# Norms between blocks in two halves of the tokens, with GpSimd adding squares

**Trace summary.** One profiled execution on the slowest core, in us unless ns is written; L12 is line 12 of the kernel. 1 busy time (PEld: TensorE's weight loads), 2 busy tenths in 40 slices (PEclk: granted clock), 3 DMA queues, 4 the chain that ended last, 5 costly groups with the idle time before them and its releaser, 6 DMA issues.

```text
span 2514.8 us, 30384 instructions
## 1 busy us (share of the span) xinstructions
PE 2475.8 (98%) x11796; PEld 1968.6 (78%) x11796; DVE 1330.1 (53%) x1735; ACT 933.7 (37%) x1361; POOL 277.0 (11%) x203
## 2 busy tenths in 40 slices
PE   9999999999999999999999999999999999999998
PEld 7866788887876778888788888877777678888886
DVE  7764642333966463243543437769984476344322
ACT  4344532323434453232332235522235554322321
POOL 1201000001110100000111123300000231111101
PEclk9999999999999999999999999999999999999999
DMA  4401222222230222222222235633342043222232
GB/s 161 147 34 68 84 100 87 97 100 101 76 126 34 84 84 101 96 88 101 84 100 96 88 109 176 214 142 120 132 155 72 26 172 122 101 100 93 76 103 80
DMA packets 46183, 259.54 MB, mean 103 GB/s; under 512 B 5440, under 2 KB 5952, under 8 KB 23168
## 3 DMA queue, kind: packets, MB, share of 16 engines
q1 hardware_dynamic: 44224, 249.47, 28.3%
q0 software_dynamic: 640, 5.51, 0.6%
q10 hardware_dynamic: 1216, 3.15, 0.4%
HBM read 240.27 MB, written 16.78 MB: 102 GB/s over the span
## 4 chain that ended last, share of the span: by engine, by line
PE 89%; DVE 5%; ACT 4%; issue 2%; DMA 0%; POOL 0%; SPq 0%; DVEq 0%; ACTq 0%
PE gemm L445 78%; ACT w_hi L374 1%; PE gemm L657 1%; PE gemm L658 1%; PE gemm L666 1%; DVE x_sb L618 1%; PE score L1805 1%; PE score L869 1%; PE turned L880 1%; DVE w_lo L383 1%; DVE out_sb L554 1%; PE mixed L1815 1%; PE gemm L1912 1%; PE mixed L892 1%; PE turned L1875 1%
## 5 line engine op out<-in xcount | busy, mean ns | idle before, releaser
L383 DVE TENSOR_TENSOR w_lo<-w_raw,w_hi 128x2048 fp32r<-128x2048 f32 (+2 forms) x207 | 439.2, 2122 | 519.8 <-ACT w_hi L374 519.4
L445 PE MATMUL gemm<-h_hi,w_hi 128*128 128x512 f32 x1776 | 704.8, 397 | 0.8 <-ACT u_sb L2067 0.5
L445 PE MATMUL gemm<-h_hi,w_lo 128*128 128x512 f32 x1776 | 692.8, 390 | 0.0
L445 PE MATMUL gemm<-h_lo,w_hi 128*128 128x512 f32 x1776 | 692.0, 390 | 0.0
L374 ACT ACTIVATE w_hi<-w_raw 128x2048 fp32r<-128x2048 f32 (+3 forms) x217 | 381.9, 1760 | 359.8 <-PE gemm L445 327.4
L445 PEld LDWEIGHTS gemm<-h_hi,w_hi 128*128 128x128 f32 x1776 | 335.1, 189 | 81.8 <-issue 10.3
L445 PEld LDWEIGHTS gemm<-h_hi,w_lo 128*128 128x128 f32 x1776 | 333.6, 188 | 71.0
L445 PEld LDWEIGHTS gemm<-h_lo,w_hi 128*128 128x128 f32 x1776 | 334.3, 188 | 66.5 <-issue 1.0
L445 PE MATMUL gemm<-f_hi,w_hi 128*128 128x512 f32 x512 | 199.2, 389 | 0.0
L445 PE MATMUL gemm<-f_lo,w_hi 128*128 128x512 f32 x512 | 199.2, 389 | 0.0
L445 PE MATMUL gemm<-f_hi,w_lo 128*128 128x512 f32 x512 | 199.2, 389 | 0.0
(11 more groups left out here) (416 smaller groups left out, 3473.7 us busy)
## 6 DMA issues: line engine op xcount, KB each, us to landing
w_raw<-in_w SPq DMA_DIRECT2D x171, 1024.0 KB, 4.7
w_raw<-in_w SPq DMA_DIRECT2D x16, 768.0 KB, 4.0
w_raw<-in_w SPq DMA_DIRECT2D x16, 640.0 KB, 3.7
w_raw<-in_w SPq DMA_DIRECT2D x18, 512.0 KB, 3.5
trig_kept<-made SPq DMA_DIRECT2D x16, 512.0 KB, 5.8
trig<-trig_kept SPq DMA_DIRECT2D x16, 512.0 KB, 6.4
bias_t<-in_att_bias SPq DMA_DIRECT2D x2, 1536.0 KB, 9.5
decay_t<-in_c_decay SPq DMA_DIRECT2D x2, 1536.0 KB, 8.8
```

Source lines behind the costliest of these rows:

```text
L383: dve.tensor_tensor(w_lo[:, b.slot, 0:size], w_raw[:, b.slot, 0:size], w_hi[:, b.slot, 0:size].bitcast(F32), ALU.subtract).then_inc(S["w_r ...
L445: mm = pe.matmul(dst, lhs, rhs, start=b.first and k == 0 and j == 0, stop=b.last and k == b.kt - 1 and j == 2)
```

**Starting point.**

- time, median of 3: 2517.69 us
- span of the profiled execution: 2514.8 us
- PE (TensorE) busy: 2475.8 us, 98%
- DVE (VectorE) busy: 1330.1 us, 53%
- ACT (ScalarE) busy: 933.7 us, 37%
- POOL (GpSimd) busy: 277.0 us, 11%
- granted TensorE clock: 9 or more tenths in all 40 slices

**Task.**

```python
def hybrid_layer(...):
    h = rms_norm(x, g_mix_pre)
    u = h @ w_in
    ...
    mix = jnp.concatenate([y_att, y_conv, y_ret], axis=-1) @ w_out
    x = x + rms_norm(mix, g_mix_post)
    h = rms_norm(x, g_mlp_pre)
    f = jnp.square(jax.nn.relu(h @ w_up)) @ w_down
    return x + rms_norm(f, g_mlp_post)
```

**Patch.** At the four joints the tokens are taken in two halves of 256. The last block's products are made for the first half of the tokens and then for the second, in two banks, so that a bank holds one half of the tokens for both tiles of features. The post norm's sum, root, scaling and addition, the split of `x_sb`, the opening's products, the pre norm's sum and root and the evacuation are all done by half. The clock-keeping matmuls on constants (`keep_clock`) at the joints are dropped. GpSimd makes the remainders of one weight block at each joint and adds the squares of the pre norm, both of which VectorE did; VectorE handles tiles in pairs where it adds. `norm_turn` moves from the opening into the block behind it. The core of the diff:

```diff
+        HALF_OPENING = [
+            [(0, 0), (0, 1), (0, 2), (0, 3), "post", (1, 0), (1, 1), (1, 2), (1, 3),
+             (0, 4), (1, 4), (0, 5), (1, 5), (0, 6), (1, 6), (0, 7), (1, 7)],
+            [(0, 0), (0, 1), (1, 0), "first", (0, 2), (0, 3), (1, 1), (0, 4), (0, 5), (0, 6), (0, 7),
+             (1, 2), (1, 3), (1, 4), "second", (1, 5), (1, 6), (1, 7)]]
...
+        def post_total(pe, p, e):
+            pe.wait_ge(S["half_added"], 11 * p + 5)
+            pe.wait_ge(S["half_square"], 16 * p + LAST_SQUARE[e])
+            to = (o_ps, t_ps)[e][:, 0:HALF]
+            pe.matmul(to, ones[:], sq_f[:, 0, TOKENS[e]], start=True, stop=False)
+            pe.matmul(to, ones[:], sq_f[:, KD - 2, TOKENS[e]], start=False, stop=False)
+            pe.matmul(to, ones[:], sq_f[:, KD - 1, TOKENS[e]], start=False, stop=True).then_inc(S["half_sum"], 1)
+        def pre_total(pe, p, e, sq):
+            pe.wait_ge(S["half_added"], 11 * p + 5 + 3 * e + 3)
+            to = (o_ps, t_ps)[e][:, 0:HALF]
+            pe.matmul(to, ones[:], sq[:, 0, TOKENS[e]], start=True, stop=False)
+            pe.matmul(to, ones[:], sq[:, 1, TOKENS[e]], start=False, stop=True).then_inc(S["half_sum"], 1)
+        def last_in_halves(pe, parts, hi, lo, p):
+            to = last_banks(parts[0])
+            for b in parts:
+                pe.wait_ge(S["w_rest"], b.n + 1)
+                wh, wl = view(w_hi, b), view(w_lo, b)
+                steps = [(m, e) for e in range(2) for m in range(2)] if b.last else [
+                    (m, e) for m in range(2) for e in range(2)]
+                for m, e in steps:
+                    if b.first and m == 0 and b.need[e]:
+                        pe.wait_ge(S["g_free"], b.need[e])
+                    dst = to[e][:, HALF * m:HALF * m + HALF]
+                    c = slice(m * P, (m + 1) * P)
+                    for k in range(b.kt):
+                        h, r = hi[:, b.k0 + k, TOKENS[e]], lo[:, b.k0 + k, TOKENS[e]]
+                        pe.matmul(dst, wh[:, k, c], h, start=b.first and m == 0 and k == 0, stop=False,
+                                  skip_group_check=True)
+                        pe.matmul(dst, wh[:, k, c], r, start=False, stop=False, skip_group_check=True)
+                        mm = pe.matmul(dst, wl[:, k, c], h, start=False, stop=b.last and k == b.kt - 1,
+                                       skip_group_check=True)
+                        if b.last and (m, e) == (0, 1) and k == b.kt // 2 - 1:
+                            post_total(pe, p, 0)
+                    if e == 1:
+                        mm.then_inc(S["units"], 1)
+                    elif b.last and m == 1:
+                        mm.then_inc(S["half_done"], 1)
+        def opening_in_halves(pe, pair, p, sq):
+            to = opening_banks(pair)
+            need = pair[0].need + pair[1].need
+            for e in range(2):
+                order, held = HALF_OPENING[e], []
+                for n, at in enumerate(order):
+                    if at == "post":
+                        post_total(pe, p, 1)
+                        continue
+                    if at in ("first", "second"):
+                        pre_total(pe, p, int(at == "second"), sq)
+                        continue
+                    j, k = at
+                    b = pair[j]
+                    if k == 0:
+                        if e == 0:
+                            pe.wait_ge(S["w_rest"], b.n + 1)
+                        if need[2 * e + j]:
+                            pe.wait_ge(S["g_free"], need[2 * e + j])
+                    pe.wait_ge(S["half_hi"], KD * (2 * p + e) + k + 1)
+                    wh, wl = view(w_hi, b), view(w_lo, b)
+                    for m in range(2):
+                        c = slice(m * P, (m + 1) * P)
+                        dst = to[e][j][:, HALF * m:HALF * m + HALF]
+                        pe.matmul(dst, wh[:, k, c], h_hi[:, k, TOKENS[e]], start=k == 0 and m == 0, stop=False,
+                                  skip_group_check=True)
+                        pe.matmul(dst, wl[:, k, c], h_hi[:, k, TOKENS[e]], start=False, stop=False,
+                                  skip_group_check=True)
+                    held.append(j)
+                    if n + 1 < len(order) and order[n + 1] == (1 - j, k):
+                        continue
+                    pe.wait_ge(S["half_lo"], KD * (2 * p + e) + k + 1)
+                    for j in held:
+                        wh = view(w_hi, pair[j])
+                        for m in range(2):
+                            mm = pe.matmul(to[e][j][:, HALF * m:HALF * m + HALF], wh[:, k, m * P:(m + 1) * P],
+                                           h_lo[:, k, TOKENS[e]], start=False, stop=k == KD - 1,
+                                           skip_group_check=True)
+                            if k == KD - 1 and e == 1:
+                                mm.then_inc(S["units"], 1)
+                        if k == KD - 1 and e == 0:
+                            mm.then_inc(S["half_done"], 1)
+                    held = []
...
+        def root_half(act, p, e, part):
+            src = (o_ps, t_ps)[e][:, 0:HALF]
+            at = (pre_at if part == "pre" else post_at)(p, e)
+            act.wait_ge(S["half_sum"], at)
+            act.activation(rs[:, TOKENS[e]], src, ACT.Ln, scale=1.0 / DM,
+                           bias=eps_c[:, 0:1]).then_inc(S["half_log"], 1)
+            act.wait_ge(S["half_log"], at)
+            act.activation(rs[:, TOKENS[e]], rs[:, TOKENS[e]], ACT.Exp, scale=-0.5).then_inc(S["half_root"], 1)
+        def between_act(act, p, group, last, pair, gain, sq, copied):
+            banks = last_banks(group)
+            last_two = slice(KD - 2, KD)
+            def square_last(e):
+                if copied:
+                    src = both(banks[e])
+                else:
+                    act.wait_ge(S["g_free"], group.t0 + e + 1)
+                    src = out_sb[:, last_two, TOKENS[e]]
+                act.activation(sq_f[:, last_two, TOKENS[e]], src, ACT.Square).then_inc(S["half_square"], 1)
+            def copy_last(e):
+                if copied:
+                    act.activation(out_sb[:, last_two, TOKENS[e]], both(banks[e]), ACT.Copy).then_inc(S["g_free"], 1)
+            def hi_of(e, k):
+                act.wait_ge(S["h_x"], 9 * p + X_AT[e][k])
+                act.activation(h_hi[:, k, TOKENS[e]], x_sb[:, k, TOKENS[e]], ACT.Copy,
+                               scale=gain[:, k:k + 1]).then_inc(S["half_hi"], 1)
+            def square_pair(e, k):
+                act.activation(sq[:, k:k + 2, TOKENS[e]], x_sb[:, k:k + 2, TOKENS[e]],
+                               ACT.Square).then_inc(S["half_square"], 1)
+            act.wait_ge(S["half_done"], 3 * p + 1)
+            square_last(0)
+            copy_last(0)
+            root_half(act, p, 0, "post")
+            round_half(act, last.n + 2, 0)
+            hi_of(0, 0)
+            hi_of(0, 1)
+            square_pair(0, 0)
+            round_half(act, last.n + 2, 1)
+            hi_of(0, 2)
+            hi_of(0, 3)
+            square_last(1)
+            square_pair(0, 2)
+            hi_of(0, 4)
+            hi_of(0, 5)
+            root_half(act, p, 1, "post")
+            square_pair(0, 4)
+            copy_last(1)
+            hi_of(0, 6)
+            hi_of(0, 7)
+            square_pair(0, 6)
+            for k in range(0, KD, 2):
+                hi_of(1, k)
+                hi_of(1, k + 1)
+                square_pair(1, k)
+            root_half(act, p, 0, "pre")
+            round_block(act, pair[0].n + 2)
+            root_half(act, p, 1, "pre")
+        def between_dve(dve, p, group, gain, next_gain, copied):
+            def scale(e, k):
+                if copied:
+                    dve.wait_ge(S["g_free"], group.t0 + (e + 1 if k >= KD - 2 else 0))
+                dve.scalar_tensor_tensor(out=out_sb[:, k, TOKENS[e]], in0=out_sb[:, k, TOKENS[e]],
+                                         scalar=gain[:, k:k + 1], in1=rs[:, TOKENS[e]], op0=ALU.mult,
+                                         op1=ALU.mult).then_inc(S["normed"], 1)
+            def rest(e, k):
+                dve.wait_ge(S["half_hi"], KD * (2 * p + e) + k + 1)
+                dve.scalar_tensor_tensor(out=h_lo[:, k, TOKENS[e]], in0=x_sb[:, k, TOKENS[e]],
+                                         scalar=next_gain[:, k:k + 1], in1=h_hi[:, k, TOKENS[e]].bitcast(F32),
+                                         op0=ALU.mult, op1=ALU.subtract).then_inc(S["half_lo"], 1)
+            before = ()
+            for e in range(2):
+                dve.wait_ge(S["half_root"], post_at(p, e))
+                for tiles in GROUPS[e]:
+                    for n, k in enumerate(tiles):
+                        scale(e, k)
+                        if n < len(before):
+                            rest(*before[n])
+                    dve.wait_ge(S["normed"], KD * (2 * p + e) + tiles[-1] + 1)
```

(168 more changed lines are left out.)

150 lines of the change are left out of this document (70 added, 80 removed).

**Estimate beforehand.** At the joints TensorE is ahead of a ScalarE and VectorE chain. Each joint saves 4 us, less 1 us of wait and 1 to 2 of contention: about 2 us, 8 in all, giving 2510 us, range 2502 to 2519.

**Outcome.** Slower: a run takes 1.4% more time than it did.

The kernel after took 2550.99 us (median of four runs) where the kernel before took 2517.78 us in the same comparison: a ratio of 1.0135, interval 1.0123 to 1.0146. It is slower by 33.2 us.

A forecast was written before the change was run, and what follows sets the result against it.

The forecast's parts named there:

- the price of the contention: At each joint, GpSimd working beside VectorE on weight remainders and additions was expected to cost 1 to 2 us more.
- The rival that it named: At the joints, contention makes the second piece's remainder and early tiles 5 us late each, giving 2522 us; slower: chance 0.14.
- 16 us of gain: Over the four joints, the saving without waits: 4 us less per joint, 16 us in all, not all expected to come.
- Removing the clock-keeping matmuls: At the joints, the four clock-keeping matmuls go, listed with the nearly vanishing 6.2 us before the opening.
- A joint without waits: Each joint, if TensorE never waits, was to take about 26 us, 4 us less.
- The sums over features: At each joint, going from four matmuls of 512 columns to ten of 256 was estimated at about 2 us either way.
- The splitting of the products: At the joints, a split matmul costs 0.238 instead of 0.230 us: 0.8 us per opening, 0.4 or 0.8 for last blocks.
- the "about 2" behind the 8 us: Net gain left per joint after wait and contention: about 2 us, 8 us in all.
- the 1 us that was estimated: At each joint, TensorE's wait because early tiles come slower than it eats them, estimated at 1 us.

**Why the prediction was wrong.**

It forecast 2510 us, with 2502 to 2519 as the range. The measured time is 2550.99 us. The direction was wrong, and so was the size.

**The main cause: GpSimd holds VectorE.** About 22 of the 33.2 us come from the work that the change gave to GpSimd. It gave GpSimd two weight remainders of 2.4 us and six additions of 1.3 to 1.5 us at each joint, while VectorE made the first tiles for TensorE. A 128x256 instruction of 0.48 us on VectorE took up to 2.63 us, ending 0.28 us behind GpSimd's, and TensorE waited for the tiles that came late by it. Putting the remainders back on VectorE alone took the time from 2550.99 to 2538.81 us. With one VectorE instruction moved ahead at the last joint as well (see below) it was 2532.18, and leaving out GpSimd's additions of squares then brought 2522.45. So the two kinds of GpSimd work are worth about 12 and 10 us. The starving of TensorE and the fall of its clock behind it are contained in that.

**The step that failed** was the price of the contention. The prediction had seen both engines slowed where they had worked together, five additions in 9.44 us on GpSimd and a remainder of 3.38 us instead of 2.28 us on VectorE, and took 1 to 2 us a joint for it, and did not say how one engine slows the other. It is a stop: with what follows from it, it measured 5.5 us a joint (12.2 and 9.7 us, divided by 4), because a stop that hits the tile TensorE waits for next delays TensorE too.

The rows behind these two sums already show the stop when they are taken one by one. The last two of the five additions on GpSimd ran from 1602.08 to 1603.38 us and from 1603.52 to 1606.68. VectorE's remainder began at 1602.14, just behind the first of them, and its 3.38 us are its own 2.28 and a hold of 1.1. It ended at 1605.52, and the last addition, which had begun while it ran, took 3.16 us instead of 1.3. The engine that begins second waits. A small VectorE instruction just ahead shows it more plainly: 0.43 us alone, it took 1.40 and ended 0.29 us behind the third addition.

The rival that it named, contention making the early tiles late by 5 us per joint, was the right one, and its price of 5 us was near the 5.5 measured; but it was set against 16 us of gain that was not there. That rival spoke of tiles only, and the measured 5.5 us hold the fall of the clock too, so part of the nearness is luck.

**A step left out: the clock.** Removing the clock-keeping matmuls (four matmuls on constants at each joint) was counted as pure gain, and no fall of the clock was priced. At the first joint the clock was at 0.50 for 4.9 us in which TensorE worked, 2.4 us lost, and filling the waits with matmuls on constants alone took 9.1 us off the kernel after. This overlaps with the cause above: with GpSimd's pre norm additions and remainders gone the clock was 1.00 at the first joint without any filling.

**Another left out: the order at the last joint.** VectorE's remainder of the next weight block stood behind a gate that waits for a table load, Silu and GpSimd. TensorE waited 5.29 us for it. Moving that one instruction ahead of the gate took 7.9 us off.

**The gain was mis-sized.** A joint without waits was to take about 26 us, 4 us less than before. The sums over features were taken as about 2 us before and after. Before, four matmuls of 512 columns took 0.86 us each, 3.4 us; after, ten of 256 columns take 0.43 us each, 4.3 us. The splitting of the products was sized well: a product of 256 columns took 0.12 us. Counted for the first joint, 288 products at 0.12 and 4.3 us of sums make 38.9 us, against 40.97 us before: 2.1 us to win, not 4, and only with no wait at all. With GpSimd out of the joint and the clock at 1.00 it took 41.16 us. So even that kernel, 2522.45 us, did not beat the one before. In the sum itself, 4 us less 1 us of wait and 1 to 2 us of contention leave 1 to 2 us a joint, and the "about 2" behind the 8 us took the upper end.

What held: the work did move as described, TensorE no longer stands idle between the last product and the opening, and the early tiles came slower than TensorE took them. The wait only moved a few microseconds later, to the second and third tile. With GpSimd's remainders and pre norm additions gone TensorE still waited 1.5 us at the first joint, near the 1 us that was estimated.

**What stays open:** the remaining 4 us between 2522.45 us and the kernel before (2518.04 in that comparison) were not taken apart by a run. The holds' part and the clock's part of the 22 us were not separated from each other. Whether the additions can be done elsewhere at less cost was not tried.

**What to carry to other kernels.**

Before work is moved from VectorE to GpSimd, ask whether VectorE sets the pace just then: at the first joint every VectorE instruction that began while a GpSimd one ran ended only behind it, seven in all, so the moved work still took VectorE's time, and more of it: two remainders on GpSimd held it for 1.8 and 2.2 us, and VectorE makes one in 1.2. Look too at where the tensors lie: a VectorE addition with one input in PSUM ran through beside GpSimd in its usual 0.68 us. Read contention from single pairs of instructions, start and end, and not from a mean. And where TensorE is to be fed tile by tile, look at the first two or three tiles: at the first joint 5.1 us of waits cost another 2.4 us in clock, and matmuls on constants in the waits, which look like waste, kept it and won 9.1 us over the four joints.

**What the runs showed of the hardware that was not expected.**

- A VectorE instruction with its tensors in SBUF that meets a running GpSimd one waits for its end: the five 128x256 ones at the first joint end 0.28 or 0.29 us behind it, where such an instruction alone takes 0.48 us, and the two 128x512 additions 0.55 us behind it, where one alone takes 0.69.
- With one input in PSUM a VectorE addition was not stopped: 0.68 us, all of it while GpSimd made a remainder of 2.36 us.
- GpSimd is stopped in the same way when it begins second: a 128x512 addition of 1.30 us took 2.88 and 3.16 us and ended 1.16 us behind the VectorE remainder that it met. At the first joint, where the VectorE instructions that it met were short and nearly done, its additions took 1.30 to 1.46 us.
- From 265 to 271 us TensorE was busy for 2.3 of 6 us, in several pieces, and its clock fell to 0.50 at about 270.3. It stayed there for 4 us more while TensorE was fully busy again. In the kernel without GpSimd's remainders and pre norm additions TensorE was busy for 4.5 us of the same stretch, and the clock stayed at 1.00.
